# State-space output of a hybrid encoder: Z built by VectorE alone, chunk matmuls in eight tiles of the array

## The edit

Z of both directions is built by VectorE, in three operations of 1024 columns for each direction (real and imaginary plane in one operation). For that the powers pw get a third plane, the negated imaginary part, and another layout; Z is laid out by step, then pair. Z of the backward direction has two buffers, and it is built one unit ahead of the forward one. In a chunk's matmuls, group r of a pair t goes to rows 64 r and columns 32 t of the array, so that eight tiles are in use, and the two r write different PSUM banks. Chunk 0 waits for both halves of the attention output. The tile rowt takes the place of dist, which is therefore loaded at unit 32 rather than 5, after the last transpose of rowt. The scan's copy of a^8 is a tile of its own (a8r).

```diff
-        pw = at("pw", "A1", 8 * K1, [P, 9, 2, GRP])
+        pw = at("pw", "A1", 8 * K1, [P, 3, 2 * NPC, STEPS + 1, PC])
-        Z = [at(f"Z{d}", "A2", 4 * K1 * d, [P, 2, PC, P]) for d in range(2)]
+        Z0 = at("Z0", "A2", 0, [P, 2, STEPS, PC, GP])
+        Z1 = [at("Z1a", "A2", 4 * K1, [P, 2, STEPS, PC, GP]), at("Z1b", "A4", 4 * K1, [P, 2, STEPS, PC, GP])]
-        rowt = at("rowt", "A1", 12 * K1 + 512, [P, 384])
+        rowt = at("rowt", "C", 4 * P, [P, 384])
...
-        def z_build(e, link, d, ch, tmp):
-
+        def z_build(e, link, d, ch):
+
+            zt = Z1[ch % 2] if d else Z0
             dj = d * PAIRS + PC * ch
...
-            cmul(e, link, out(0), out(1), powers(0), powers(1), coef(0), coef(1), t0, neg=True
-                 ).then_inc(z_ready[d], 1)
+            k0, step = (1, PC * GP) if d == 0 else (1, -PC * GP)
+            s0 = 0 if d == 0 else (STEPS - 1) * PC * GP
+
+            def powers(plane, stride):
+                return view(pw, (plane * 2 * NPC + d * NPC + ch) * PW1 + k0 * PC,
+                            [[stride * 2 * NPC * PW1, 2], [PC, STEPS], [1, PC], [0, GP]])
+
+            def coef(ri, stride):
+                return view(c_in, ri * GRP * GP + dj * GP, [[stride * GRP * GP, 2], [0, STEPS], [GP, PC], [1, GP]])
+            out = view(zt, s0, [[STEPS * PC * GP, 2], [step, STEPS], [GP, PC], [1, GP]])
+            link(e.tensor_tensor(out, powers(0, 0), coef(0, 1), ALU.mult))
+            link(e.tensor_tensor(ztmp, powers(1, 1), coef(1, -1), ALU.mult))
+            e.tensor_tensor(out, out, ztmp, ALU.add).then_inc(z_ready[d], 1)
             link.own(z_ready[d])
...
-                if n == 5:
+                if n == 32:
+                    sp.wait_ge(rows_turned, NA + 1)
                     sp.dma_start(dist[:], io["dist"]).then_inc(late_load, 16)
                     sp.dma_start(dsk[:], io["d_skip"]).then_inc(late_load, 16)
...
-                        pe.wait_ge(o_ready, 1)
+                        pe.wait_ge(o_ready, 2)
                     else:
                         pe.wait_ge(yr_out, ch)
                     for r in range(2):
                         for t in range(4):
-                            mm(view(mis, P * r, [[1, P]], 32 * t, 32), U[:, 2 * PC * ch + 4 * r + t], Tm[ch % 2][:, 4 * r + t],
+                            mm(view(mis, 512 * r, [[1, P]], 32 * t, 32), U[:, 2 * PC * ch + 2 * t + r], Tm[ch % 2][:, 2 * t + r],
                                start=True, stop=False)
-                        for d in range(2):
-                            for ri in range(2):
+                    for d in range(2):
+                        z = Z1[ch % 2] if d else Z0
+                        for ri in range(2):
+                            for r in range(2):
                                 for t in range(4):
-                                    j, g2 = 2 * r + t // 2, t % 2
-                                    ins = mm(view(mis, P * r, [[1, P]], 32 * t, 32),
-                                             view(H, d * (HD + 64) + PAIRS * ri + PC * ch + j, [[64, CHUNKS]], 64 * g2, 64),
-                                             view(Z[d], (ri * PC + j) * P, [[1, P]], 64 * g2, 64),
+                                    ins = mm(view(mis, 512 * r, [[1, P]], 32 * t, 32),
+                                             view(H, d * (HD + 64) + PAIRS * ri + PC * ch + t, [[64, CHUNKS]], 64 * r, 64),
+                                             view(z, ri * PC * P + t * GP, [[PC * GP, STEPS], [1, GP]], 64 * r, 64),
                                              start=False, stop=d == 1 and ri == 1)
...
-                ch, odd = (0, n != 48) if n < C0 else divmod(n - C0 - 1, 2)
-                if 0 <= ch < NPC and not odd and (ch or n == 48):
-                    if ch:
+                ch, odd = divmod(n - C0, 2)
+                if n in (48, 49) or 1 <= ch < NPC:
+                    if n == 48:
+                        dve.wait_ge(lag_done, NA)
+                        z_build(v, link, 0, 0)
+                    elif n == 49:
+                        dve.wait_ge(pv_done, HEADS)
+                        z_build(v, link, 1, 0)
+                    elif odd:
                         dve.wait_ge(out_done, ch)
-                    z_build(v, link, 0, ch, ztmp[0])
+                        z_build(v, link, 0, ch)
+                    else:
+                        z_build(v, link, 1, ch)
...
-            for ch in range(NPC):
-                if ch:
-                    pool.wait_ge(out_done, ch)
-                z_build(g, link, 1, ch, ztmp[1])
```

More of the change, by code:

```diff
@@ L184, in encoder @@
         ks = [at(f"ks{d}", "A2", 4 * K1 * d, [P, GRP * GP]) for d in range(2)]
-        Z = [at(f"Z{d}", "A2", 4 * K1 * d, [P, 2, PC, P]) for d in range(2)]
+        Z0 = at("Z0", "A2", 0, [P, 2, STEPS, PC, GP])
+        Z1 = [at("Z1a", "A2", 4 * K1, [P, 2, STEPS, PC, GP]), at("Z1b", "A4", 4 * K1, [P, 2, STEPS, PC, GP])]
         Tm = [at("Tm0", "GB", 4 * K1, [P, 2 * PC, STEPS * GP]), at("Tm1", "A4", 0, [P, 2 * PC, STEPS * GP])]
-        rowt = at("rowt", "A1", 12 * K1 + 512, [P, 384])
-        yr = at("yr", "A1", 14 * K1 + 512, [P, 256])
+        yr = at("yr", "A1", 15 * K1, [P, 256])
         ptmp = at("ptmp", "A4", 0, [P, 2, 512])
@@ L212, in encoder @@
         cbd = [const(f"cbd{d}", 2 * PC * 2 * GP) for d in range(2)]
-        ztmp = [at("ztmp0", "A1", 12 * K1 + 512, [P, 512]), at("ztmp1", "C", 4 * (c_off[0] - 512), [P, 512])]
+        a8r = at("a8r", "A1", 14 * K1 + 768, [P, GRP])
+        ZT = c_off[0] - 512 - P
+        zspan = at("zspan", "C", 4 * P, [P, ZT + 512])
+        ztmp = view(zspan, 0, [[ZT, 2], [PC * GP, STEPS], [GP, PC], [1, GP]])
         dsk = const("dsk", GRP)
@@ L351, in cmul @@
             return e.tensor_tensor(out_im, out_im, tmp, ALU.subtract if neg else ALU.add)
+        PW1 = (STEPS + 1) * PC
         def v_build(e, link, i, tmp):
@@ L359, in powers @@
                 k0, dk = (7, -1) if d == 0 else (0, 1)
-                return view(pw, (k0 * 2 + ri) * GRP + dj, [[1, PC], [dk * 2 * GRP, STEPS], [0, GP]])
+                return view(pw, (ri * 2 * NPC + d * NPC + ch) * PW1 + k0 * PC, [[1, PC], [dk * PC, STEPS], [0, GP]])
             def coef(ri):
@@ L374, in v_build @@
             link.own(v_ready[d])
-        def z_build(e, link, d, ch, tmp):
+        def z_build(e, link, d, ch):
+            zt = Z1[ch % 2] if d else Z0
             dj = d * PAIRS + PC * ch
[L380 to L389, removed]
-            cmul(e, link, out(0), out(1), powers(0), powers(1), coef(0), coef(1), t0, neg=True
-                 ).then_inc(z_ready[d], 1)
+            k0, step = (1, PC * GP) if d == 0 else (1, -PC * GP)
[9 more added lines that the diff above has]
+            e.tensor_tensor(out, out, ztmp, ALU.add).then_inc(z_ready[d], 1)
             link.own(z_ready[d])
         def scan_steps(e, link, i0, i1):
-            ar = view(pw, 16 * GRP, [[PAIRS, 2], [0, 2], [1, PAIRS]])
+            ar = view(a8r, 0, [[PAIRS, 2], [0, 2], [1, PAIRS]])
             ai = view(a8, 0, [[2 * PAIRS, 2], [PAIRS, 2], [1, PAIRS]])
@@ L739, in _ @@
                     for r in range(2):
-                        ins = nc.tensor.transpose(view(mis, 512 + P * r, [[1, P]]), yr[:, P * r:P * r + P], ident[:])
+                        ins = nc.tensor.transpose(view(mis, 1024 + P * r, [[1, P]]), yr[:, P * r:P * r + P], ident[:])
                     ins.then_inc(y_turned, 1)
@@ L1131, in _ @@
                         act.wait_ge(y_turned, ch)
-                    a(yr[:], view(mis, 0, [[1, 256]]), ACT.Copy).then_inc(yr_out, 1)
+                    a(yr[:], view(mis, 0, [[512, 2], [1, P]]), ACT.Copy).then_inc(yr_out, 1)
                     own(yr_out)
@@ L1284, in s5_prep @@
                     dve.wait_ge(s5_sin, 3)
-                    link(v.memset(view(pw, 0, [[1, GRP]]), 1.0))
-                    link(v.memset(view(pw, GRP, [[1, GRP]]), 0.0))
-                    a1r, a1i = pw[:, 1, 0], pw[:, 1, 1]
+                    link(v.memset(pw[:, 0, :, 0], 1.0))
+                    link(v.memset(pw[:, 1, :, 0], 0.0))
+                    a1r, a1i = st[:, 12], st[:, 13]
                     link(tt_(t0, half, half, ALU.mult))
@@ L1291, in s5_prep @@
                     link(tt_(a1i, mag, sin, ALU.mult))
+                    for ri in range(2):
+                        link(v.tensor_copy(pw[:, ri, :, 1], view(st, (12 + ri) * GRP, [[PC, 2 * NPC], [1, PC]])))
                     link(ts(t0, a1r, -1.0, None, ALU.add))
@@ L1308, in s5_prep, with src @@
                     for have in (1, 2, 4):
-                        def src(ri, k0, cnt, step=2 * GRP):
-                            return view(pw, (2 * k0 + ri) * GRP, [[step, cnt], [1, GRP]])
+                        def src(ri, k0, cnt, step=PC):
+                            return view(pw, ri * 2 * NPC * PW1 + k0 * PC, [[step, cnt], [PW1, 2 * NPC], [1, PC]])
                         a_re, a_im = src(0, have, have, 0), src(1, have, have, 0)
@@ L1313, in s5_prep @@
```

(30 more changed lines are left out.)

## The program it belongs to

```python
# 64 groups of 16 channels, 64 complex states each, two directions
mag = exp(lr * dt); a_re = mag * cos(li * dt); a_im = mag * sin(li * dt)
bb = f * b                                        # complex
bu = einsum('gnp,bsgp->bsgn', bb, ug)             # complex
h = associative_scan(h[t] = a * h[t-1] + bu[t])   # complex, per direction
y_dir = einsum('gpn,bsgn->bsgp', c_re, h_re) - einsum('gpn,bsgn->bsgp', c_im, h_im)
y = gelu(y_f + y_b + d * ug)
s_out = y * sigmoid(y @ w_glu)
```

## The kernel as it stood

| what | value |
|---|---|
| median of the timed runs | 1646.28 us |
| profiled execution, its span | 1645.36 us, 1643.6 us |
| busy over the span: PE, DVE, ACT, POOL | 1526.8, 674.5, 381.6, 205.7 us |
| busy from 480 to 500 us: PE, DVE, ACT, POOL | 19.15, 19.55, 6.23, 15.01 us |
| granted TensorE clock from 480 to 500 us | 1.00 |
| DMA from 480 to 500 us | 0.73 of 16 engines, 225 GB/s |
| DMA in most of the expert stage | 427 GB/s |
| chain that ended last, by engine | PE 61%, DMA 21%, DVE 13%, ACT 3% |

### Profiler output for the unedited kernel

The page is one execution under the profiler, slowest core; times in us unless marked ns, Lnnn a source line. Parts: engine busy times, 40 slices in busy tenths (PEclk is TensorE's granted clock), DMA queues, the critical chain, the costliest instruction groups (busy, mean ns, idle before and its releaser), DMA issues.

```text
span 1643.6 us, 20425 instructions
## 1 busy us (share of the span) xinstructions
PE 1526.8 (93%) x8346; PEld 860.5 (52%) x8346; DVE 674.5 (41%) x806; ACT 381.6 (23%) x457; POOL 205.7 (13%) x129
## 2 busy tenths in 40 slices
PE   6999999889999999989999999988988988988987
PEld 5977777677777988863433432423323323223221
DVE  6779788889996565320111111201201110110111
ACT  6445555664234544301000000000000000000000
POOL 0567730004662000000000000000000000000000
PEclk9999999999999999989999999999999999999999
DMA  8684447336566565799999999999999999999998
GB/s 296 208 202 129 129 141 193 107 121 193 162 187 193 192 230 188 283 388 409 426 427 426 427 427 428 427 427 428 428 427 427 427 427 427 427 427 427 427 427 336
DMA packets 156631, 527.31 MB, mean 321 GB/s; under 512 B 42624, under 2 KB 53504, under 8 KB 107920
## 3 DMA queue, kind: packets, MB, share of 16 engines
q1 hardware_dynamic: 156560, 526.33, 83.0%
HBM read 521.05 MB, written 5.18 MB: 320 GB/s over the span
## 4 chain that ended last, share of the span: by engine, by line
PE 61%; DMA 21%; DVE 13%; ACT 3%; issue 1%; SPq 1%; DVEq 0%; ACTq 0%
DMA buf<-in_w 20%; PE acc L909 17%; PE acc L903 9%; PE acc L577 8%; PE acc L579 7%; PE acc L578 7%; DVE wlo L1250 4%; PE mis L833 4%; PE acc L861 3%; ACT whi L990 1%; PE mis L674 1%; SPq L510 1%; DVE Z L349 1%; DVE ztmp L347 1%; DVE Z L346 1%
## 5 line engine op out<-in xcount | busy, mean ns | idle before, releaser
L909 PE MATMUL acc<-buf,gT 128*64 128x512 f32 x2048 | 473.9, 600 | 34.9 <-DMA buf<-in_w 34.3
L909 PEld LDWEIGHTS acc<-buf,gT 128*64 128x64 f32 x2048 | 133.9, 136 | 357.8 <-issue 245.3
L1250 DVE TENSOR_TENSOR wlo<-raw,whi 128x2048 fp32r<-128x2048 f32 x100 | 245.9, 2459 | 127.3 <-ACT whi L990 125.6
L990 ACT ACTIVATE whi<-raw 128x2048 fp32r<-128x2048 f32 x100 | 191.8, 1918 | 309.5 <-PE acc L579 300.9
L903 PE MATMUL acc<-buf,hT 128*64 128x512 f32 x928 | 211.0, 597 | 21.3 <-DMA buf<-in_w 12.4
L577 PE MATMUL acc<-whi,xh 128*128 128x512 f32 x448 | 180.0, 402 | 0.0
L579 PE MATMUL acc<-whi,xl 128*128 128x512 f32 x448 | 176.1, 393 | 0.0
L578 PE MATMUL acc<-wlo,xh 128*128 128x512 f32 x448 | 176.0, 393 | 0.0
L1613 DVE TENSOR_TENSOR hid<-sgm,acc 128x512 f32<-128x512 f32 x16 | 11.0, 688 | 325.3 <-PE acc L909 325.3
L903 PEld LDWEIGHTS acc<-buf,hT 128*64 128x64 f32 x928 | 66.0, 136 | 146.5 <-issue 107.7
L1590 DVE TENSOR_TENSOR xo<-acc,xo 128x1024 f32<-128x1024 f32 x60 | 73.5, 1225 | 141.2 <-PE acc L861 141.2
(11 more groups left out here) (286 smaller groups left out, 1691.7 us busy)
## 6 DMA issues: line engine op xcount, KB each, us to landing
buf<-in_w SPq DMA_DIRECT2D x380, 1024.0 KB, 26.0
raw<-in_w_in SPq DMA_DIRECT2D x64, 1024.0 KB, 5.4
raw<-in_w_out SPq DMA_DIRECT2D x16, 1024.0 KB, 5.0
raw<-in_w_attn_up SPq DMA_DIRECT2D x8, 1024.0 KB, 5.6
raw<-in_w_ssm_up SPq DMA_DIRECT2D x8, 1024.0 KB, 5.1
Tm<-lag_scratch SPq DMA_DIRECT2D x64, 64.0 KB, 4.5
raw<-in_w_glu SPq DMA_DIRECT2D x4, 1024.0 KB, 5.0
extra<-in_w SPq DMA_DIRECT2D x4, 1024.0 KB, 13.8
```

Of the source, the lines that this page charges most:

```text
L909: ins = mm(acc[64 * h:64 * h + 64, int(w == "w3")], gT[:, 2 * k + i, SLOTS * e2:SLOTS * e2 + SLOTS], b[:, 1024 * i + 512 * h:1024 * i + 51 ...
L990: a(whi[:, n % SPL], raw[:, n % RAW], ACT.Copy).then_inc(hi_ready, 1)
L1250: tt_(wlo[:, n % SPL], raw[:, n % RAW], whi[:, n % SPL].bitcast(F32), ALU.subtract).then_inc(lo_ready, 1)
```

## Expected

VectorE, the tighter engine, was to bound the output chunks at 14.3 or 13.0 us a period (TensorE 13.5), averaging 13.9 against 15.49: seven times 1.5, 10.5 us saved, net 10 after small costs. Predicted 1636.5 us, range 1630 to 1642.

## Timing with the edit

About level: a run takes 0.18% more time than it did.

| kernel | median, us | runs | ratio to before, 95% interval |
|---|---|---|---|
| before, beside it | 1646.22 (1643.94 to 1647.32) | 12 | |
| changed | 1649.47 (1645.66 to 1652.32) | 12 | 1.0018 (1.001 to 1.0027) |

The changed kernel is slower by 0.18%, about 3 us, where a gain of 10 us was forecast. Its profiled execution took 1649.54 us, with a span of 1647.4 us.

A forecast was written before the change was run, and what follows sets the result against it.

The forecast's parts named there:

- a shorter period of the eight output chunks: Output chunks, about 398 to 508 us: period falls from 15.49 to about 13.9 us, seven times 1.5 us saved.
- the costs of up to 2 us that it named: Chunk 0's wait for the second attention half, 1 us; extra operations of powers and later dist load, at most 1 us.
- at most 1 us: Extra operations of the powers and the later load of dist together cost no more than 1 us.
- the term of 4.65 us for two splits in a period: VectorE in the output chunks: two splits (wlo) of a period take 4.65 us with GpSimd idle, 2.29 us measured for one.
- 14.3: VectorE's period in the output chunks where it includes 1.25 us for the gate product, four of the periods.
- 13.0: VectorE's period in us in the output chunks without the gate product: Z 7.5, two splits 4.65, U update 0.9.
- 0.7 us off a chunk: TensorE's two Z passes, 1.12 us each, may overlap in eight tiles: 0.7 us off its 14.2 us period.
- the value forecast: Output chunks: average period about 13.9 us, with buffers of three units smoothing VectorE and TensorE.
- 13.5 us a period: TensorE's work per output-chunk period with eight tiles, down from 14.2 us.
- put at about zero together with what the neighbouring operations get back: Chunk 0: waits 1 us; its Z1 on VectorE costs 3.7 us, given back by nearby scan and split operations GpSimd had slowed.
- The way named for ending slower: Z operations at 1.85 us make VectorE's period 17.5 us, seven times 2 us more, 1660 us; slower given 0.06.

## Review

### Why the prediction was wrong

**The forecast.** It was 1636.5 us, 10 us faster, from a shorter period of the eight output chunks. Measured were 1649.47 us, 0.18% slower: the first chunk starts 8.8 us later than before, and from the first to the last chunk only 5.8 us are gained instead of 10.5. The sum itself did not quite close: 10.5 us less the costs of up to 2 us that it named give 8.5 to 10.5, and 10 was put down.

**The main cause: the load of dist, put down as "at most 1 us" together with the extra operations of the powers.** The load itself lands 2.6 us after its issue and does no harm. What costs is its place in SyncE's program: behind a wait for the last transpose of rowt (the tile that now shares dist's place), and ahead of the next weight loads. This wait is the main cause of the slower time. TensorE runs several units behind the loads, so that transpose comes at 239.27 us, while SyncE reached the wait after its issue at 218.2 us. For 22 us no weight unit was issued, ScalarE waited 11.3 us for its raw unit, VectorE 12.4 us for the next split (wlo = raw - whi; 4.2 before) and TensorE 5.2 us. Behind that pause TensorE's granted clock was 0.50 from 250 to 254 us, the lower of its two levels, and its 16 transposes of qk took 3.65 us instead of 1.91. With the same load and wait moved four units later the kernel took 1640.32 instead of 1649.47 us; put alone into the kernel before, they raised it from 1646.54 to 1653.68 us. Over three pairs of kernels the stall cost 7 to 10 us. The wait and its place stood in the diff, and the time of the transpose could be read from the trace of the kernel before.

**That the early stall would stay to the end** was not weighed at all. Behind it VectorE is busy 105 of the 120 us from 280 to 400 us and has little room to make it up. With the wait put alone into the kernel before, the first step of VectorE's scan came 7.5 us late, and the first chunk 6.7; in the changed kernel, against the same kernel with the load four units later, it was 9.5 us (245.39 to 254.84) and 8.4. What is left over, 0.7 and 1.1 us, is no more than profiles of equal code differ by at that chunk (1.8 us).

**VectorE's period: right about GpSimd, wrong about TensorE.** The second step that failed is the term of 4.65 us for two splits in a period. The forecast took Z in 1024 columns at 1.22 us an operation, and they took 1.225. It also had the contention with GpSimd gone, and Z's operations show it gone: 1.5 us for 512 columns beside GpSimd and 0.69 without. The page SBUF — State Buffer of the Trainium skill (section Who interferes with whom) says that a VectorE operation with two SBUF inputs contends with a GpSimd one that reads SBUF; the trace agrees with that. But the forecast took both splits of a period at 2.3 us. The one behind the chunk did fall from 3.15 to 2.29 us. The one beside the chunk took 3.10 us, with GpSimd idle, where it had taken 2.29 before. So the period was 15.2 us where 14.3 had been worked out, and 13.95 where 13.0 had been, and the stretch from the first chunk to the last became 5.8 us shorter instead of 10.5.

**The eight tiles: right for TensorE, harmful for the kernel.** The forecast took 0.7 us off a chunk, and 0.95 came off (2.88 to 1.93 us). That gain was worth nothing, since TensorE waited 1.9 us for VectorE ahead of the chunk, and the eight tiles slowed VectorE by 0.8 us in each period. With the state matmuls (H times Z) back in four tiles and the rest as changed, the chunk took 2.56 us, so that 0.6 of the 0.95 us are the eight tiles' own; the split beside it took 2.31 us, and the kernel 1645.24 us: 4.2 us faster than with eight tiles. The stretch then took 97.5 us, or 13.9 us a period. That this is the value forecast is in part luck: the forecast had TensorE at 13.5 us a period in eight tiles and VectorE as the tighter engine, while here TensorE, in four tiles, is busy without a gap, and nearly every period, with the gate product or without, is 13.9 us.

**What held.** The wait of chunk 0 for the second attention half and the Z of the backward direction built ahead of it were put at about zero together with what the neighbouring operations get back; with the load of dist four units later, the first chunk started at 398.40 us against 398.01 before. What is gained or lost up to the last chunk is handed on nearly in full: that chunk came 3.0 us later with the change, and 11.3 us earlier with the load moved and four tiles; the first of the loads of the experts' weights behind it 2.1 us later and 11.6 us earlier. From there to the end each kernel took 966 to 968 us. With the load of dist four units later and the state matmuls in four tiles the kernel took 1635.02 us, 11.5 us less than before. The forecast of 1636.5 us had the size of the work on Z right, and missed two costs that stood beside it.

**The way named for ending slower** was that the strided, broadcast operands of Z cost half as much again. They cost nothing: 1.225 us, as for a plain operation of that size. The kernel ended slower for another reason.

### What to carry to other kernels

A load that takes a reused place brings a wait into the loading engine's program, and all later loads stand behind it: look up in the trace when the awaited event happens, against when that engine gets there, and put the load where the event is already past (here four units later, worth 7 to 10 us). Before an engine with slack is made faster, ask what that does to the one that sets the period: packing small matmuls more densely took 0.6 us a period off TensorE, which then waited, and added 0.8 us to VectorE, which had no room.

### What was not expected of the hardware

Small float32 matmuls (64 rows by 32 columns of the array) in all eight tiles slow VectorE and ScalarE beside them in this kernel, with GpSimd idle. Every split that ran alongside a chunk took 3.10 to 3.15 us instead of 2.29, in all eight chunks of the changed kernel, and 2.92 to 3.13 us in the seven chunks that met one with the load of dist four units later. In the remaining chunk of that kernel, which met other work, a rounding of ScalarE took 2.75 instead of 1.92 us, and two operations of VectorE 0.86 and 0.81 instead of 0.43 and 0.42 us. That is 0.8 us lost in the 1.35 to 1.42 us that the state matmuls of a chunk last, so about four tenths of full speed meanwhile, as an estimate. In four tiles, with the same operands, the split took 2.29 to 2.32 us. The page SBUF — State Buffer of the Trainium skill (section SBUF: two separate sides) states that on the engines' side only the port pair shared by VectorE and GpSimd causes contention; this case's runs show a slowdown with GpSimd idle, and the measurement decides. What is contended for was not isolated and stays open; no run separates the number of tiles from the higher rate of the matmuls, or from the two PSUM banks that the two groups write.

The tiles overlap, but not fully: the 64 records of a chunk's state matmuls took 1.99 us in four tiles (463.16 to 465.15) and 1.35 us in eight (466.05 to 467.40), a factor of 1.5. The page TensorE: Matmul & The Clock Gate of the Trainium skill (Part 3: Packing small matmuls — row/col tiling) says that tiles at different rows and columns run concurrently; the trace agrees in direction, with that factor.
